# Four groups of work moved in the mixer's order, and two waits split by 128 rows, in a one-core decoder layer

## The chip, the cores and the metric

The kernel runs on one core of a Trainium2 chip. The metric is the time of one execution on the device in microseconds; the time of the kernel before is the median of three runs.

## The reference

One decoder layer is computed for 512 prompt tokens and 8 x 4 sample tokens with shared weights, all in float32 (D = 1024, T = 544 tokens in all). The part that the change touches is the mixer:

```python
h = rmsnorm(x, norm_mix);  proj = h @ w_in          # u | z | gate_a | gate_b
y_a, pool_new = pool_mixer(u, ...)                  # trailing means of 2, 4, 8, 16 rows, then pool_mix
zm = z + (z of the token before - z) * mu           # r, k, v, wd, ad, gd are columns of zm
a = sigmoid(a0 + ad @ a2);  g = sigmoid(gd) @ g2
kk = k * k_k / max(norm of k * k_k over a head, 1e-12)
S = S * w + (S @ -kk) (kk * a)^T + v k^T;  o = S @ r    # per token, 8 heads of 64 x 64
y_b = (group_norm(o) * ln_w + ln_b + bonus) * g
merged = sigmoid(gate_a) * (y_a @ w_branch_a) + sigmoid(gate_b) * (y_b @ w_branch_b)
x = x + merged @ w_out
```

After it come a mixture of 32 experts (top 2 of one of 4 groups), an embedding gate and the last norm.

## The kernel before

Everything is written per engine by hand, with semaphores. In the mixer activations lie with channels on the 128 partitions and the 544 tokens along the free dimension, in blocks of 128 channels. Most of the work of TensorE is a list, `plan`, of groups; `group(n)` (matmuls on L984) computes one block of 128 channels for 544 tokens into the PSUM pair `PB[n % 2]`, as two halves of 272 tokens. The profile records each matmul of these groups as two instructions, so a group with eight 128-row products (z, u, ga, gb) has 32 records, one with four (ba, bb) 16, and one with a single product (lw, la, nrm, bon, mix, mean, var, g2) 4. With two PSUM pairs, group n can begin only when the product of group n - 2 has been taken out, by ScalarE (third field "a" in the plan) or VectorE ("v"). Each engine runs through its own instructions in the order written.

The order before is: the z groups 12 and 13 (low-rank inputs), z 4 to 7 (k); four lw groups (decay), four la groups (rate); four nrm groups (norms of the keys); u 0, z 0, u 1, z 1 and so on to z 3 (pool inputs and r); z 8 to 11 (v). Then the first triangle pass (L1011, 8 chunks of small products, 128 recorded matmuls), four bon groups, four mix groups, and eight pairs ga, ba. After it come the chunked recurrence and the sample tokens, gb 0 to 2, four mean groups, gb 3, four var groups, gb 4 to 7, four g2 groups, eight bb groups, and w_out (L1227, `project`).

What the steps of the prediction touch:

- A z product is taken by ScalarE (L536) into one of two buffers, then mixed with its shifted self by VectorE (`lerp`, L701 to L704).
- ScalarE squares the four blocks of k (`square_k`, L513) ahead of taking lw 0; each needs its lerp. It takes the lw and la products with Sigmoid (L550), the nrm products with Sqrt (L553), u with Copy (L558). A change between Sigmoid, Sqrt and Exp shows as ACT_TABLE_LOAD.
- VectorE takes the norms, floors and inverts them (L721 to L723); ScalarE waits for that before its exponentials (L519), which stand behind taking z 1.
- In the triangle pass the chunks use two PSUM banks in turn, so chunk c waits until VectorE has masked chunk c - 2 (L766). The pass waits for VectorE's four bonus terms (L747); the masks stand on VectorE behind lerp 11. GpSimd, behind the last mask, stores the triangles to memory and loads them back; VectorE then inverts them in a long loop beside the ga and ba groups.
- VectorE takes the bon products (L770).
- Output squares: behind taking gb 3 (L607) ScalarE squares the four output blocks (L635), each once VectorE has taken its mean, and then takes the var products with Sqrt (L637).
- bb 0 waits until VectorE has taken all four g2 products (L862). w_out waits until VectorE has written all eight blocks of `merged` (L867 and L869).
- Weights of z, u, ga, gb, ba and bb come on SyncE's queue (L351) into a ring of five, in the order of the plan, each when the group that used its slot is done. SyncE loads expert weights from L1435 on: the first two pairs once all of `merged` is written, the third after five stores of normed rows, and those of pair 3 and later when the products of three pairs before are done.

Of the kernel before, what the change touches and what calls it, by code (L numbers as in the profile page):

```python
# [7 lines left out]
ALU = mybir.AluOpType  # L8
# [3 lines left out]
P = 128  # L12
D = 1024
KD = D // P
# [110 lines left out]
def mixer(nc, a, o, arena, PB, PQ, bank, kept, shared):  # L125
# [76 lines left out]
    plan += [("z", 12, "a"), ("z", 13, "a")]  # L202
    plan += [("z", 4 + j, "a") for j in range(J)]
    plan += [("lw", j, "a") for j in range(J)] + [("la", j, "a") for j in range(J)]
    plan += [("nrm", j, "a") for j in range(J)]
    for j in range(J):
        plan += [("u", j, "a"), ("z", j, "a")]
    plan += [("z", 8 + j, "a") for j in range(J)]
    N0 = len(plan)
# [281 lines left out]
    def scalar(act):  # L491
# [35 lines left out]
        for n, (kind, i, eng) in enumerate(plan):  # L527
            if n == N1:
                break
            if eng != "a":  # L530
                continue
            if kind == "z":
                if zpos[i] >= 2:
                    act.wait_ge(shift_mixed, zpos[i] - 1)
                act.wait_ge(product_ready, n + 1)
                nc.scalar.activation(half(zx[:, zpos[i] % 2, 1:1 + T]), big(n), ACT.Copy).then_inc(act_took_product, 1)  # L536
                if i == 1:
                    take_exponentials()
                if zpos[i] == 1:
                    act.wait_ge(shift_mixed, 1)  # L540
                    nc.scalar.activation(twa[0:64, :], twa[0:64, :], ACT.Tanh).then_inc(tanh_ready, 1)
                    act.wait_ge(shift_mixed, 2)
                    nc.scalar.activation(sgd[:, :], sgd[:, :], ACT.Sigmoid).then_inc(gate_sigmoid_ready, 1)
            if kind in ("lw", "la"):
                if (kind, i) == ("lw", 0):
                    for j in range(J):
                        square_k(j)
                act.wait_ge(product_ready, n + 1)
                dst, b = (SG, W0) if kind == "lw" else (A, A0)
                nc.scalar.activation(half(dst[:, i, :]), big(n), ACT.Sigmoid, bias=vec[:, b + i:b + i + 1]).then_inc(act_took_product, 1)  # L550
            if kind == "nrm":
                act.wait_ge(product_ready, n + 1)
                nc.scalar.activation(half(NR[:, i, :]), big(n), ACT.Sqrt).then_inc(act_took_product, 1)  # L553
            if kind == "u":
                if i:
                    act.wait_ge(pooled_ready, i)
                act.wait_ge(product_ready, n + 1)
                nc.scalar.activation(half(ux[:, 15:15 + T]), big(n), ACT.Copy).then_inc(act_took_product, 1)  # L558
            if kind == "ga":
                if i >= 2:  # L560
                    act.wait_ge(dve_took_product, taken(index["ba", i - 2]))
                act.wait_ge(product_ready, n + 1)
                nc.scalar.activation(half(sga[:, i % 2, :]), big(n), ACT.Sigmoid).then_inc(act_took_product, 1)  # L563
# [61 lines left out]
        for n in range(N1 + 3, len(plan)):  # L625
            kind, i, eng = plan[n]
            if eng != "a":
                continue
            if kind == "gb":
                take_gate(n)  # L630
            if kind == "var":
                if i == 0:
                    for j in range(J):
                        act.wait_ge(dve_took_product, taken(index["mean", j]))
                        nc.scalar.activation(SQ[j], OT[:, j, :], ACT.Square).then_inc(output_squares_ready, 1)  # L635
                act.wait_ge(product_ready, n + 1)
                nc.scalar.activation(half(SQ[i]), big(n), ACT.Sqrt, bias=c_("eps")).then_inc(act_took_product, 1)  # L637

# [10 lines left out]
    def vector(dve):  # L649
# [95 lines left out]
        v.tensor_tensor(ARs[:, :, 1, :], R[:, :, NPR:T], CS[:, :, NPR:T], ALU.mult)  # L745
        for j in range(J):
            v.scalar_tensor_tensor(KQ[:, j, :], R[:, j, :], vec[:, RKW + j:RKW + j + 1], K[:, j, :], ALU.mult, ALU.mult).then_inc(bonus_terms_ready, 1)  # L747
        for i in (8, 9, 10, 11):
            lerp(i)

        def take_mix(g):
            n = index["mix", g]
# [6 lines left out]
            dve.wait_ge(product_ready, n + 1)  # L759
            v.tensor_tensor(half(merged[:, m, :]), big(n), half(sga[:, m % 2, :]), ALU.mult).then_inc(dve_took_product, 1)  # L760

        strict = c_("gmask")[:, 0:64]
        for c in range(C):
            dve.wait_ge(pass1_products, c + 1)
            g = bank[4 + c % 2][:, 0:256].rearrange("p (j t) -> p j t", j=J)
            v.tensor_tensor(GM[:, c * J:(c + 1) * J, :], g, strict.unsqueeze(1).to_broadcast([P, J, 64]), ALU.mult).then_inc(pass1_masked, 1)  # L766
        for j in range(J):
            n = index["bon", j]
            dve.wait_ge(product_ready, n + 1)
# [158 lines left out]
    def tensor(pe):  # L928
# [12 lines left out]
        def group(n):  # L941
            kind, i, _ = plan[n]
            if n >= 2:
                took(pe, n - 2)
            u = unit_of(kind, i)
            if u is not None:
                pe.wait_ge(weights_loaded[u % NU], 16 * (u // NU + 1))
            if kind in ("z", "u", "ga", "gb"):
                wt = ring[:, u % NU, :].rearrange("p (k m) -> p k m", k=KD)
                ops = [(wt[:, k, :], hT[:, k, :]) for k in range(KD)]  # L950
            if kind in ("ba", "bb"):
                wt = ring[:, u % NU, :].rearrange("p (k m) -> p k m", k=4)
                rhs = pooled if kind == "ba" else OT
                if (kind, i) == ("ba", 0):
                    pe.wait_ge(dve_took_product, taken(index["mix", 3]))
                if (kind, i) == ("bb", 0):
                    took(pe, index["g2", J - 1])
                ops = [(wt[:, k, (i % 2) * P:(i % 2) * P + P], rhs[:, k, :]) for k in range(J)]
            if kind in ("lw", "la"):
                pe.wait_ge(tanh_ready, 1)  # L960
                pe.wait_ge(zeros_written, 4)
                pe.wait_ge(low_rank_loaded, 48)
                ops = [((w2z if kind == "lw" else a2z)[:, i * P:(i + 1) * P], twa[:, :])]
            if kind == "nrm":
                pe.wait_ge(key_squares_ready, i + 1)
                ops = [(pair, NR[:, i, :])]
            if kind == "mix":
                pe.wait_ge(pool_mix_loaded, 16)
                pe.wait_ge(pooled_ready, i + 1)
                ops = [(mixw[:, i, :], pooled[:, i, :])]  # L970
            if kind == "bon":
                pe.wait_ge(bonus_terms_ready, i + 1)
                ops = [(pair, KQ[:, i, :])]
            if kind == "mean":
                pe.wait_ge(chunk_output_taken, C + 1)
                ops = [(pairmean, OT[:, i, :])]
            if kind == "var":
                pe.wait_ge(output_squares_ready, i + 1)
                ops = [(pairmean, SQ[i])]
            if kind == "g2":  # L980
                ops = [(g2w[:, i * P:(i + 1) * P], sgd[:, :])]
            for h in range(2):
                for k, (w, x) in enumerate(ops):
                    last = pe.matmul(PB[n % 2][:, h, 0:HT], w, x[:, h * HT:(h + 1) * HT], start=(k == 0), stop=(k == len(ops) - 1))  # L984
            last.then_inc(product_ready, 1)

        for n in range(N0):
            if n == 1:
# [7 lines left out]
            if plan[n][:2] == ("lw", 0):  # L996
                pe.wait_ge(pool_state_loaded, 16)
                pe.wait_ge(small_taken, SMALL["vectors"])
                for g in range(J):
                    last = pe.transpose(bank[4][:, g * 120:(g + 1) * 120], pl_in[:, g * P:(g + 1) * P], ident[0:120, 0:120])  # L1000
                last.then_inc(small_turned, 1)
            group(n)

        pe.wait_ge(small_taken, SMALL["pool_state"])
        pe.wait_ge(bonus_terms_ready, J)
        for c in range(C):
            if c >= 2:
                pe.wait_ge(pass1_masked, c - 1)
            for h in range(H):
                j, rows_q = h // 2, slice(64 * (h % 2), 64 * (h % 2) + 64)  # L1010
                last = pe.matmul(bank[4 + c % 2][rows_q, j * 64:j * 64 + 64], BKp[rows_q, j, c, 1, :], ARp[rows_q, j, c, 0, :], start=True, stop=True)  # L1011
            last.then_inc(pass1_products, 1)

        for n in range(N0, N1):
            group(n)
# [199 lines left out]
            last.then_inc(states_turned, 1)  # L1215
        for n in range(N1 + 3, len(plan)):
            group(n)
        pe.wait_ge(merged_ready, KD)
        pe.wait_ge(w_out_loaded, 16)
        pe.wait_ge(states_turned_taken, WT_N)  # L1220

        def project(g):
            n, q = g // 2, g % 2
            if g >= 4:
                pe.wait_ge(x1_ready, g - 3)
            for k in range(KD):
                last = pe.matmul(bank[4 + g % 4], merged[:, k, n * P:n * P + P], WO[:, k, 512 * q:512 * q + 512], start=(k == 0), stop=(k == KD - 1))  # L1227
            last.then_inc(w_out_product, 1)

# [865 lines left out]
```

## Time and profile before

| what | value |
|---|---|
| median of 3 runs | 929.97 us (929.72 to 930.95) |
| the profiled execution, its own time | 931.19 us |
| its span, first to last instruction | 929.4 us |
| TensorE busy in the span | 827.6 us (89%) |
| mean granted clock of TensorE | 0.944 of full speed |

The times in the profile are counted from the span's start. An entry of a timeline or a chain stands at its start, with its duration behind it. An idle time in brackets is the time that the engine did nothing before the entry, and the arrow names what ended it. PE is TensorE's matmuls, PEld its weight loads, DVE VectorE, ACT ScalarE, POOL GpSimd, SPq SyncE's queue.

### The profile page before, as it was taken

How to read it: one execution, taken by the hardware profiler on the slowest of the kernel's cores; microseconds unless marked ns; L12 is line 12 of the kernel's file. 1: busy time of each engine (PE TensorE's matmuls, PEld its weight loads, DVE VectorE, ACT ScalarE, POOL GpSimd, SP SyncE). 2: the span in 40 equal slices, each digit the busy share in tenths (PEclk: the TensorE clock that was granted, in tenths of full speed). 3: DMA queues.
4: the chain of work that ended last, by engine and by line, in shares of the span. 5: the costliest groups of instructions: out<-in, count | busy, mean ns of one | idle time of the engine just before them, and what ended most of it. 6: DMA issues, size and time to landing. Idle time of an engine off the chain costs nothing.

```text
span 929.4 us, 10982 instructions
## 1 busy us (share of the span) xinstructions
PE 827.6 (89%) x4638; PEld 527.4 (57%) x4638; DVE 328.7 (35%) x543; ACT 158.8 (17%) x287; POOL 117.1 (13%) x154
## 2 busy tenths in 40 slices
PE   4998999999998988999999993699988879789996
PEld 3886888788886877467784552243333323234442
DVE  4126775489102423518231227221110101105423
ACT  3215141100003320023001011011110010113322
POOL 0000556100300040300000000201101010011100
PEclk9999999999998998799999996599998999989998
DMA  9220222212421020132718626299999999977010
GB/s 264 75 68 24 79 80 69 68 47 75 136 72 45 2 58 14 28 70 64 301 28 361 272 89 250 93 384 421 420 420 419 421 420 421 420 286 285 23 45 28
DMA packets 71757, 165.99 MB, mean 179 GB/s; under 512 B 7834, under 2 KB 48102, under 8 KB 59413
## 3 DMA queue, kind: packets, MB, share of 16 engines
q1 hardware_dynamic: 65661, 151.52, 43.2%
q0 software_dynamic: 6048, 13.77, 5.0%
q8 instruction: 37, 0.61, 0.3%
q14 instruction: 11, 0.09, 0.0%
HBM read 155.41 MB, written 17.90 MB: 186 GB/s over the span
## 4 chain that ended last, share of the span: by engine, by line
PE 84%; issue 5%; DVE 5%; ACT 3%; DMA 1%; POOL 1%; SPq 0%; POOLq 0%; DVEq 0%; ACTq 0%
PE PB L984 37%; PE PB L1889 14%; PE PQ L1897 6%; PE PQ L1997 6%; PE PQ L1227 6%; PE PB L1882 2%; PE PB L1971 2%; PE PQ L1053 1%; PE PQ L1201 1%; DMA arena<-in_x_prompt 1%; PE PB L1172 1%; PE PQ L1233 1%; PE PB L1252 1%; PE PB L1912 1%; PE PB L1118 1%
## 5 line engine op out<-in xcount | busy, mean ns | idle before, releaser
L984 PE MATMUL PB<-arena 128*128 128x272 f32 x1472 | 348.5, 399 | 6.7 <-ACT arena L550 1.8
L984 PEld LDWEIGHTS PB<-arena 128*128 128x128 f32 x1472 | 280.7, 193 | 71.5 <-ACT arena L550 3.7
L1889 PE MATMUL PB<-arena 128*64 128x512 f32 x512 | 129.5, 664 | 27.8 <-issue 25.6
L1889 PEld LDWEIGHTS PB<-arena 128*64 128x64 f32 x512 | 44.4, 151 | 101.6 <-issue 101.0
L1780 DVE TENSOR_TENSOR arena<-arena,PB 128x256 f32<-128x256 f32 x16 | 6.7, 421 | 198.4 <-ACT arena L1584 198.4
L1897 PE MATMUL PQ<-arena 128*64 128x512 f32 x256 | 58.4, 598 | 1.1 <-ACT arena L1588 1.1
L1227 PE MATMUL PQ<-arena 128*128 128x512 f32 x128 | 56.2, 594 | 1.6 <-DVE arena L869 1.6
L1997 PE MATMUL PQ<-arena 128*128 128x512 f32 x128 | 56.4, 594 | 1.1 <-DVE arena L1688 1.1
L1513 POOL DMA_INDIRECT yd<-arena,idxT x16 | 16.0, 1001 | 209.5 <-ACT arena L1595 199.6
L1997 PEld LDWEIGHTS PQ<-arena 128*128 128x128 f32 x128 | 23.8, 190 | 29.9 <-issue 29.8
L1227 PEld LDWEIGHTS PQ<-arena 128*128 128x128 f32 x128 | 23.9, 190 | 29.8 <-issue 27.7
L1509 POOL DMA_INDIRECT arena<-hd,idxT x16 | 16.4, 1024 | 184.2 <-issue 182.1
L1897 PEld LDWEIGHTS PQ<-arena 128*64 128x64 f32 x256 | 17.5, 136 | 30.5 <-issue 28.8
L1584 ACT ACTIVATE arena<-PB 128x256 f32<-128x256 f32 x16 | 6.1, 383 | 163.8 <-PE PB L1889 163.8
L1882 PEld LDWEIGHTS PB<-cst,arena 128*128 128x128 f32 x128 | 16.1, 195 | 18.0 <-issue 18.0
L876 DVE TENSOR_TENSOR arena<-arena,PQ 128x512 f32<-128x512 f32 (+1 forms) x10 | 6.9, 686 | 51.6 <-PE PQ L1227 49.0
L701 DVE COPY arena<-arena 128x9 f32<-128x9 f32 x14 | 4.4, 314 | 57.2 <-ACT arena L536 57.1
L1882 PE MATMUL PB<-cst,arena 128*128 128x128 f32 x128 | 19.3, 296 | 5.7 <-DMA arena<-hd,idxT 5.7
L536 ACT ACTIVATE arena<-PB 128x544 f32<-128x544 f32 x14 | 8.8, 625 | 89.1 <-PE PB L984 76.0
L784 DVE TENSOR_TENSOR arena<-arena 128x1 f32<-128x1 f32 (+30 forms) x31 | 23.1, 746 | 1.8 <-DMA arena<-mmd 0.8
L1775 DVE TENSOR_TENSOR arena<-PB,gffn 128x512 f32<-128x512 f32 x32 | 20.5, 681 | 7.4 <-PE PB L1882 7.4
L563 ACT ACTIVATE arena<-PB 128x544 f32<-128x544 f32 x8 | 5.0, 623 | 94.6 <-PE PB L984 94.6
(335 smaller groups left out, 810.7 us busy)
## 6 DMA issues: line engine op xcount, KB each, us to landing
arena<-in_expert_gate SPq DMA_DIRECT2D x16, 2048.0 KB, 27.2
arena<-in_expert_up SPq DMA_DIRECT2D x16, 2048.0 KB, 33.0
arena<-in_expert_down SPq DMA_DIRECT2D x16, 2048.0 KB, 33.0
arena<-in_w_in SPq DMA_DIRECT2D x34, 512.0 KB, 4.1
arena<-in_x_prompt SPq DMA_DIRECT2D x8, 512.0 KB, 11.3
arena<-in_w_out SPq DMA_DIRECT2D x1, 4096.0 KB, 13.5
hd<-arena SPq DMA_DIRECT2D x8, 512.0 KB, 3.6
arena<-in_w_ple_gate SPq DMA_DIRECT2D x2, 2048.0 KB, 11.4
```

The lines of the kernel that those rows point to most:

```text
L784: link(v.tensor_tensor(tm, XTi[:, 0:t, 0:t], MT[:, 0:t, t].unsqueeze(1).to_broadcast([P, t, t]), ALU.mult))
L984: last = pe.matmul(PB[n % 2][:, h, 0:HT], w, x[:, h * HT:(h + 1) * HT], start=(k == 0), stop=(k == len(ops) - 1))
L1053: last = pe.matmul(bank[4 + q][:, j * 128:j * 128 + 128], BK[rows_q, j, c * 128:(c + 1) * 128], AR[rows_q, j, c * 128:(c + 1) * 128], star ...
L1227: last = pe.matmul(bank[4 + g % 4], merged[:, k, n * P:n * P + P], WO[:, k, 512 * q:512 * q + 512], start=(k == 0), stop=(k == KD - 1))
L1509: pool.indirect_dma_start(xg[x], None, hd, bass.IndirectOffsetOnAxis(ap=index, axis=0), bounds_check=2 * T - 1, oob_is_err=False).then_inc ...
L1513: pool.indirect_dma_start(yd, bass.IndirectOffsetOnAxis(ap=index, axis=0), yb[x], None, bounds_check=2 * T - 1, oob_is_err=False).then_inc ...
L1775: ins = v.tensor_tensor(xgT[b % 2][:, 4 * h:4 * h + 4, :], bank[h].rearrange("p (k t) -> p k t", k=4), bc(gffn[:, 4 * h:4 * h + 4].unsquee ...
L1882: last = pe.transpose(bank[k // 4][:, (k % 4) * P:(k % 4) * P + P], xg[b % NG][:, k:D:KD], ident)
L1889: last = pe.matmul(bank[2][64 * e:64 * e + 64, :].rearrange("p (q f) -> p q f", q=2), xgT[x][:, k, 64 * e:64 * e + 64], gu, start=(k == 0) ...
L1897: last = pe.matmul(bank[4 + 2 * x + q][64 * e:64 * e + 64, :], hidT[x][:, k, 64 * e:64 * e + 64], dn[:, k, 512 * q:512 * q + 512], start=( ...
L1971: last = pe.matmul(projected(g), pT[:, k, n * P:n * P + P], wproj[:, k, 512 * q:512 * q + 512], start=(k == 0), stop=(k == 1))
L1997: last = pe.matmul(bank[4 + g % 4], hTn[:, k, n * P:n * P + P], WG[:, k, 512 * (g % 2):512 * (g % 2) + 512], start=(k == 0), stop=(k == KD ...
```

## The change

The group u 0 moves from behind the nrm groups to ahead of them. ScalarE squares a block of k ahead of each la product instead of all four ahead of lw 0, and runs one small Sqrt on `ss` behind la 3. The triangle pass moves on TensorE from behind z 11 to ahead of z 10, its masks on VectorE from behind lerp 11 to behind lerp 9. The output squares move ahead of taking gb 3. In bb 0, and in the first w_out product, each 128-row product waits only for its own block.

```diff
-    plan += [("nrm", j, "a") for j in range(J)]
-    for j in range(J):
+    plan += [("u", 0, "a")] + [("nrm", j, "a") for j in range(J)] + [("z", 0, "a")]
+    for j in range(1, J):
         plan += [("u", j, "a"), ("z", j, "a")]
...
             if kind in ("lw", "la"):
-                if (kind, i) == ("lw", 0):
-                    for j in range(J):
-                        square_k(j)
+                if kind == "la":
+                    square_k(i)
...
+                if (kind, i) == ("la", J - 1):
+                    nc.scalar.activation(ss[:, :], ss[:, :], ACT.Sqrt).then_inc(table_warm, 1)
...
             if kind == "gb":
-                take_gate(n)
-            if kind == "var":
-                if i == 0:
+                if i == 3:
                     for j in range(J):
                         act.wait_ge(dve_took_product, taken(index["mean", j]))
                         nc.scalar.activation(SQ[j], OT[:, j, :], ACT.Square).then_inc(output_squares_ready, 1)
+                take_gate(n)
+            if kind == "var":
...
-        for i in (8, 9, 10, 11):
-            lerp(i)
+        lerp(8)
+        lerp(9)
+        strict = c_("gmask")[:, 0:64]
+        for c in range(C):
+            dve.wait_ge(pass1_products, c + 1)
+            g = bank[4 + c % 2][:, 0:256].rearrange("p (j t) -> p j t", j=J)
+            v.tensor_tensor(GM[:, c * J:(c + 1) * J, :], g, strict.unsqueeze(1).to_broadcast([P, J, 64]), ALU.mult).then_inc(pass1_masked, 1)
+        lerp(10)
+        lerp(11)
...
-                if (kind, i) == ("bb", 0):
-                    took(pe, index["g2", J - 1])
...
                 for k, (w, x) in enumerate(ops):
+                    if (kind, i, h) == ("bb", 0, 0):
+                        took(pe, index["g2", k])
...
         for n in range(N0):
...
+            if plan[n][:2] == ("z", 10):
+                first_triangles()
             group(n)
...
-        pe.wait_ge(merged_ready, KD)
...
             for k in range(KD):
+                if g == 0:
+                    pe.wait_ge(merged_ready, k + 1)
```

`first_triangles` holds the lines of the pass unchanged, with both of its waits; the old places of the pass and of the masks are gone.

## Rows read from the trace of the kernel before

**Rows 1.** The page, part 4: the chain that ended last, by engine.

```profile
PE 84%; issue 5%; DVE 5%; ACT 3%; DMA 1%; POOL 1%; SPq 0%; POOLq 0%; DVEq 0%; ACTq 0%
```

**Rows 2.** Waits of TensorE, 20 to 490 us (total, times, longest in us).

```profile
PE PQ L1011 <- DVE arena L766: 2.1, 1, 2.1
...
PE PB L984 <- ACT arena L550: 1.8, 1, 1.8
...
PE PB L984 <- ACT arena L637: 1.5, 1, 1.5
PE PB L984 <- ACT arena L635: 1.3, 1, 1.3
...
PE PB L984 <- DVE arena L862: 0.9, 1, 0.9
...
PE PB L984 <- ACT arena L553: 0.8, 1, 0.8
```

**Rows 3.** Timeline from the first lw group until u 0 is taken.

```profile
69.38 2.01 PE L984 MATMUL PB<-arena 128*128 128x272 f32 x8
69.75 2.82 ACT L513 ACTIVATE arena<-arena 128x544 f32<-128x544 f32 x4
...
73.22 8.07 PE L984 MATMUL PB<-arena 128*128 128x272 f32 x32 [1.83 <-ACT arena L550]
...
79.33 0.71 ACT L550 ACTIVATE arena<-PB,arena 128x544 f32<-128x544 f32 x1 [0.20 <-PE PB L984]
80.07 1.28 ACT L553 ACT_TABLE_LOAD   x1
...
81.36 1.14 ACT L553 ACTIVATE arena<-PB 128x544 f32<-128x544 f32 x2
...
91.57 0.63 ACT L558 ACTIVATE arena<-PB 128x544 f32<-128x544 f32 x1 [6.77 <-PE PB L984]
```

**Rows 4.** Timeline of the inverse norms, and of the exponentials that wait for them.

```profile
88.95 1.29 DVE L721 TENSOR_SCALAR arena<-arena 128x2176 f32<-128x2176 f32 x1
...
104.06 2.42 DVE L723 SCALAR_TENSOR_TENSOR arena<-arena 128x2176 f32<-128x2176 f32 x1
...
114.28 1.28 ACT L519 ACT_TABLE_LOAD   x1
```

**Rows 5.** Timeline around z 9 and z 11.

```profile
149.79 3.28 DVE L747 SCALAR_TENSOR_TENSOR arena<-arena 128x544 f32<-128x544 f32 x4
...
157.63 0.63 ACT L536 ACTIVATE arena<-PB 128x544 f32<-128x544 f32 x1 [6.71 <-PE PB L984]
...
172.30 0.62 ACT L536 ACTIVATE arena<-PB 128x544 f32<-128x544 f32 x1 [6.71 <-PE PB L984]
...
174.89 0.76 DVE L766 TENSOR_TENSOR arena<-PQ,arena 128x256 f32<-128x256 f32 x2
...
181.24 0.72 DVE L770 TENSOR_TENSOR arena<-PB,arena 128x544 f32<-128x544 f32 x1 [0.68 <-PE PB L984]
```

**Rows 6.** The chain in the triangle pass.

```profile
175.37 1.19 PE PQ L1011 x32
...
176.58 3.51 PE PQ L1011 x64
```

**Rows 7.** Stretches: us, busy of PE, PEld, DVE, ACT, POOL, granted clock, DMA, GB/s.

```profile
175.40:180.10 4.70, 4.68 (x97) 4.43 (x97) 2.36 (x6) 0.00 (x0) 0.00 (x0) 0.64 0.01 3
180.10:188.00 7.90, 7.90 (x32) 5.56 (x33) 5.58 (x8) 0.00 (x0) 4.01 (x5) 1.00 0.33 68
...
417.00:422.00 5.00, 2.21 (x9) 1.57 (x10) 0.15 (x1) 4.97 (x8) 0.00 (x0) 1.00 0.32 107
```

**Rows 8.** The chain between gb 3 and the var groups.

```profile
417.61 2.18 ACT arena L635 x4
```

**Rows 9.** The page, part 5: the w_out products.

```profile
L1227 PE MATMUL PQ<-arena 128*128 128x512 f32 x128 | 56.2, 594 | 1.6 <-DVE arena L869 1.6
```

**Rows 10.** Waits of SyncE's queue, 480 to 830 us.

```profile
SPq L1435 <- PE PB L1889: 82.5, 10, 36.2
```

More of the change, by code:

```diff
@@ L760, in take_ba @@
             v.tensor_tensor(half(merged[:, m, :]), big(n), half(sga[:, m % 2, :]), ALU.mult).then_inc(dve_took_product, 1)
[L762 to L766, printed above, removed]
         for j in range(J):
@@ L983, in group, with first_triangles @@
                 for k, (w, x) in enumerate(ops):
+                    if (kind, i, h) == ("bb", 0, 0):
+                        took(pe, index["g2", k])
                     last = pe.matmul(PB[n % 2][:, h, 0:HT], w, x[:, h * HT:(h + 1) * HT], start=(k == 0), stop=(k == len(ops) - 1))
             last.then_inc(product_ready, 1)
+        def first_triangles():
+            pe.wait_ge(small_taken, SMALL["pool_state"])
+            pe.wait_ge(bonus_terms_ready, J)
+            for c in range(C):
+                if c >= 2:
+                    pe.wait_ge(pass1_masked, c - 1)
+                for h in range(H):
+                    j, rows_q = h // 2, slice(64 * (h % 2), 64 * (h % 2) + 64)
+                    last = pe.matmul(bank[4 + c % 2][rows_q, j * 64:j * 64 + 64], BKp[rows_q, j, c, 1, :], ARp[rows_q, j, c, 0, :], start=True, stop=True)
+                last.then_inc(pass1_products, 1)
         for n in range(N0):
@@ L1001, in tensor @@
                 last.then_inc(small_turned, 1)
+            if plan[n][:2] == ("z", 10):
+                first_triangles()
             group(n)
[L1004 to L1012, printed above, removed]
         for n in range(N0, N1):
```

## The prediction

> **What bounds the kernel now.** I read the chain that ended last first: TensorE holds 84% of it [rows 1]. So an edit is worth what it takes out of TensorE's idle time, plus what it changes in the granted clock. The second view is the list of TensorE's waits in the mixer [rows 2]. Six of them stand at the places that the change touches: two in the lw and nrm groups (1.8 and 0.8 us), one in the triangle pass (2.1), two at the var groups (1.3 and 1.5), one at bb 0 (0.9). The wait ahead of w_out, 1.6, stands in the row of its matmuls [rows 9]. Together they are 10.0 us, 1.1% of the span: the most that these edits can give, apart from the clock.
>
> Behind w_out the expert weights keep the DMA queue busy. From pair 3 on each load waits for gate and up products of TensorE, the longest time 36.2 us [rows 10]. So that stream begins when TensorE gets there, and what the mixer saves should move everything behind it forward by as much.
>
> **lw, la, nrm and u 0.** Before, lw 0 and lw 1 take 2.01 us, 1.0 per group, and then TensorE waits 1.83 us, because ScalarE does the four squares (2.82 us) ahead of taking lw 0; near the end it waits 0.8 us (0.75 by the chain's gaps) for a table load. From the start of lw 0 at 69.38 to the taking of u 0 at 91.57 it is 22.2 us for twelve small groups and u 0 [rows 3]. A group with 32 records takes 6.71 + 0.62 = 7.33 us, by the time from one taking to the next [rows 5].
>
> After: TensorE goes through lw 0 to la 1 at 1.0 each, to 75.4, since ScalarE's 0.71 per product [rows 3] is shorter. From la 0 on ScalarE has a square (2.82 / 4 = 0.7) and a taking (0.71) for each, 1.4 us in place of 1.0. Beginning at 74.1, when lw 3 is taken, it is done with la 0 at 75.5, la 1 at 76.9, la 2 at 78.3. Group n waits for n - 2, so la 2 starts at 75.6, la 3 at 77.0, u 0 at 78.4. u 0 ends at 85.7; the four nrm groups end at 89.7, where TensorE stood at 91.5 before. The small Sqrt with its load runs from 79.7 to about 81.2, under u 0. Gain: 1.8 to 2.0, taken as **-1.9**. Bounds: at best both waits go (1.83 + 0.75 = 2.6); at worst all 2.82 of squares are exposed in place of 1.83, less the 0.75, a loss of 0.2. I take the value that the two queues give when followed step by step.
>
> The table load is priced by its row: it starts at 80.07, takes 1.28, and the Sqrt behind it starts at 81.36, so nothing else is paid [rows 3]. The Trainium skill (ScalarE: Activation LUTs, What ACT_TABLE_LOAD costs) states 1283 ns for the load and some 1380 ns of drain, 2.66 us for a switch; by that page hiding it under u 0 would be worth up to 1.4 more, an estimate, and the sum 6.6. The trace agrees on the load and shows no drain behind it, so the row decides.
>
> What becomes late here: the norms, taken at about 90.3 and not before VectorE wants them at 88.95. The inverse then ends near 107.8 instead of 106.5, while ScalarE wants it at 114.28 [rows 4] less 1.9. Some 4.5 us of slack are left, so this costs nothing. u 0 reaches GpSimd earlier. The order of the weight loads stays as it is.
>
> **The triangle pass.** Before, behind z 11: ScalarE takes the product at 172.30, lerp 11 ends when the first mask starts, 174.89 [rows 5], and chunk 2 starts at 175.37 [rows 6]. That is 3.1 us, of which two chunks fill 1; the recorded wait is 2.1 [rows 2]. After, the pass stands behind z 9, and on VectorE the masks stand behind lerp 9. lerp 9 needs the taking of z 9, which begins when TensorE has ended z 9. So the same chain, taking, lerp, mask, stands between z 9 and chunk 2, with the same lengths. VectorE isn't late for it or early: its bonus terms end at 153.07, z 9 is taken at 157.63 [rows 5]. The bonus terms are thus no new wait. The move leaves this wait whole: **0**. A gain of up to 2.1 is excluded by the order on VectorE.
>
> But the pass has covered something: VectorE's lerp 11. Now the bon groups follow z 11 at once. VectorE is in lerp 11 until 2.6 us behind the taking of z 11, and then takes bon 0 in 0.72 [rows 5], so bon 2 can start 3.4 us behind z 11. bon 0 and bon 1 fill 2.0 of it: the eight bon and mix groups, 32 records, take 7.90 us, 1.0 each [rows 7]. The loss is **+1.4**. Bounds: 0, if lerp 11 is no longer waited for; 3.1, a whole second wait as at the pass. The steps give 1.4. Queued behind the masks on VectorE are lerp 10 and 11; lerp 10's product comes 7.33 us behind the pass, so it isn't delayed. GpSimd's four stores and the load of the triangles go out two z groups earlier (14.7 us); the queue is idle there, and VectorE's long loop starts no later.
>
> **Output squares.** Four squares of 2.18 us in the chain [rows 8] go from behind taking gb 3 to under gb 3, a 7.33 us group, once the means are taken. What remains behind gb 3 is its taking, the table load and var 0. **-2.2**. Bounds: 1.3, the wait put down to L635 alone, and 2.8, both waits [rows 2]. If gb 3 were no cover, the squares would be paid ahead of taking it, and nothing gained.
>
> **bb 0.** Three 128-row products of the first half run while g2 3 is taken: six records of 7.33 / 32 = 0.23 are 1.4 us, more than the wait of 0.9. **-0.9**; bounds 0 and 0.9. **w_out.** Seven products, 14 records of 56.2 / 128 = 0.44, are 6 us against a wait of 1.6 [rows 9]. **-1.6**; bounds 0 and 1.6. The waits added in both are met when TensorE comes to them, except the last.
>
> **Sum.** -1.9 + 0 + 1.4 - 2.2 - 0.9 - 1.6 = -5.2 us. Against the profiled execution that is 931.19 - 5.2 = 926.0 (span 929.4 to 924.2). That execution was 1.2 above the median; against the median it is 929.97 - 5.2 = **924.8**.
>
> **The rivals.**
> *A second stretch at the lower clock.* Behind the wait in the pass the granted clock was 0.64 on average from 175.4 to 180.1, a mix of 1.2 and 2.4 GHz, and back at 1.00 in the bon and mix groups [rows 7]. 64 matmuls took 3.51 us where 32 took 1.19, so 1.1 us were lost [rows 6]. Now there are two gaps, 15 us apart. If the new one at bon 2 brings such a stretch too: 925.9. Against it: the waits at the var groups are 2.8 us together [rows 2], longer than the 1.4 here, and the clock stayed at 1.00 in their stretch [rows 7]. Chance 0.14.
> *The pass escapes the lower clock at its new place.* 923.7. Nothing in the order of work speaks for it; chance 0.14.
> *The expert stream keeps its start.* Its first pairs begin when `merged` is whole, which w_out's 1.6 doesn't move. If that set the end, 926.4. The waits on TensorE's products [rows 10] speak against it. Chance 0.08.
> *ScalarE's two moves give nothing*, because their squares turn out exposed at the new places: 924.8 + 1.9 + 2.2 = 928.9. Chance 0.08.
> *Slower: the bon and mix groups fall to the lower clock.* These eight small groups, with a gap ahead of them and short waits between, take 7.90 us at full clock [rows 7]. At 1.2 GHz they take twice that, +7.9: 924.8 + 7.9 = 932.7. It decides once more than 7.1 of the 7.9 are lost, so nearly the whole stretch must run at the lower level. Today's short waits there leave the clock at 1.00. Chance 0.04. The Trainium skill (TensorE: Matmul & The Clock Gate, A second HAM failure mode: psum-queue depth-cycling) tells of a kernel that cycles through PSUM banks and idles a little between groups, and whose clock goes down and up again; by that rule this stretch would fall, and the trace of before does not show it there.
>
> **How the numbers follow.** My forecast has what is left, 0.52. A measurement of this kernel can tell about 0.2%, 1.9 us, from no change, so faster is below 928.1. The forecast, the two clock cases and the stream's are faster, 0.88; the case of ScalarE's moves is within, 0.08; the last is slower, 0.04. The range: at its low end the best bounds of the first and third edit (0.7 and 0.6 more) with the escaped clock (1.1), 924.8 - 2.4, about 922.3; at its high end the stream's case with the second clock stretch, 926.4 + 1.1 = 927.5. Left out are the last two rivals and little else.
>
> **What would show it.** In the profile after: no squares ahead of the first lw product, and no table load between la 3 and the norms; TensorE done with the nrm groups some 1.9 us earlier. A wait of about 2.1 at L1011, now near 158, on VectorE's mask. A new wait of about 1.4 at the third bon group, on L770. No wait on L635 at the var groups, and the one on L637 still there. None at bb 0 on L862 or at L1227 on L869. The exponentials behind the taking of z 1, not behind VectorE's inverse. Wrong would be: chunk 2 of the pass starting at once, no wait at bon 2, a granted clock below 1 in the bon and mix groups, or the stretch from the first expert product to the end longer than before by as much as the mixer saves.

## The result, and the profile after

The changed kernel took 928.28 us, the median of 22 runs (922.80 to 934.38), against 933.42 us for the kernel before, now also over 22 runs (929.04 to 937.89). The ratio is 0.9949, with an interval of 0.9931 to 0.9967: half a per cent faster. The forecast, 924.8 over its base of 929.97, is a ratio of 0.9944. But 928.28 lies 0.8 us above the top of the stated range, and the base itself has moved: more runs of the same kernel put it 3.5 us higher than the three known ahead. The difference of these two medians, 5.1 us, is close to the 5.2 forecast; further runs of the same two kernels, below, gave 1.1 and 3.6 us, so that closeness is partly luck.

The profiled execution after took 929.21 us with a span of 927.4. First the waits of TensorE, 20 to 490 us, as in [rows 2].

```profile
PE PQ L998 <- DVE arena L755: 2.1, 1, 2.1
...
PE PB L987 <- DVE arena L773: 1.5, 1, 1.5
...
PE PB L987 <- ACT arena L638: 0.8, 1, 0.8
```

The triangle pass (now L998) still waits 2.1 us for its first mask; 1.5 us on the bon taking (L773) are new; at the var groups only the Sqrt (L638) is left of two waits, at 0.8. Those at lw 2, at the norms, at bb 0 and at w_out are gone from the list. In the timeline the first groups look like this:

```profile
69.24 0.71 ACT L549 ACTIVATE arena<-PB,arena 128x544 f32<-128x544 f32 x1 [0.65 <-PE PB L987]
...
72.75 0.74 ACT L513 ACTIVATE arena<-arena 128x544 f32<-128x544 f32 x1
...
73.39 0.70 ACT L549 ACTIVATE arena<-PB,arena 128x544 f32<-128x544 f32 x1
...
76.63 8.09 PEld L987 LDWEIGHTS PB<-arena 128*128 128x128 f32 x36 [0.48 <-ACT arena L549]
77.09 0.72 ACT L549 ACTIVATE arena<-PB,arena 128x544 f32<-128x544 f32 x1
77.83 1.28 ACT L551 ACT_TABLE_LOAD   x1
79.13 0.21 ACT L551 ACTIVATE ss<-ss 128x5 f32<-128x5 f32 x1
84.27 0.62 ACT L559 ACTIVATE arena<-PB 128x544 f32<-128x544 f32 x1 [4.93 <-PE PB L987]
...
88.72 1.31 DVE L722 TENSOR_SCALAR arena<-arena 128x2176 f32<-128x2176 f32 x1 [1.83 <-ACT arena L554]
```

ScalarE takes lw 0 as soon as it is there. A square and a taking come every 1.24 us from la 0 on (72.75, 73.39), less than the 1.44 of the two durations, because consecutive instructions overlap. The table is loaded at 77.83, while u 0 runs from 76.6 to 84.2. VectorE waits for the norms, 1.83 us, and starts on them at 88.72; in the run of before it was 88.95 [rows 4]. This execution was already 1.26 us ahead at the taking of z 7 (67.96 against 69.22), where no edit has acted yet, so counted from there VectorE starts 1.0 us later than before.

Behind z 9 and z 11 the chain that ended last reads:

```profile
154.12 0.63 ACT arena L536
...
155.89 0.80 DVE arena L705
...
156.71 0.43 DVE arena L755
157.19 0.71 PE PQ L998 x16
...
175.72 0.63 ACT arena L536
...
177.49 0.80 DVE arena L705
...
178.31 0.73 DVE arena L773
```

In the pass the taking of z 9 (154.12), the last step of lerp 9 (155.89) and the first mask (156.71) stand one behind the other, and chunk 2 starts at 157.19, 3.07 us behind the taking; it was 175.37 - 172.30 = 3.07 at the old place [rows 5, 6]. The second such chain, taking of z 11, lerp 11, taking of bon 0, is new. At the later places the chain holds little but TensorE:

```profile
420.26 0.62 ACT arena L608
420.89 0.02 issue
420.91 1.28 ACT L638
...
422.20 0.72 ACT arena L638
...
422.97 64.99 PE PB L987 x280
487.96 4.29 PE PQ L1234 x10
```

The four squares [rows 8] are out of it, and from var 2 to the first w_out product there is one unbroken piece of TensorE's work.

So each edit acted where it was meant to, and still the span is only 2.0 us shorter than the one shown before. The two profiles lose the rest in a stretch whose work for TensorE the change does not touch, from the taking of ga 7 to that of gb 3: off-diagonal products, recurrence, sample tokens. (The four squares now run on ScalarE near its end, but the taking of gb 3 at 420.26 still follows TensorE's matmuls, which end at 420.24.) The busy times by stretch (length, busy of PE, PEld, DVE, ACT, POOL, granted clock, DMA share, GB/s), first of the kernel before:

```profile
273.17:416.99 143.82, 128.10 (x1648) 101.14 (x1646) 46.46 (x88) 31.96 (x68) 21.66 (x25) 0.91 0.15 35
```

and after the change:

```profile
154.12:204.18 50.06, 46.35 (x310) 37.62 (x309) 31.20 (x73) 3.78 (x6) 4.02 (x5) 1.00 0.23 64
179.10:185.30 6.20, 6.20 (x26) 4.48 (x27) 4.36 (x6) 0.00 (x0) 0.00 (x0) 1.00 0.00 0
...
270.24:420.26 150.02, 134.62 (x1649) 107.15 (x1648) 46.47 (x88) 34.71 (x71) 21.42 (x25) 0.85 0.14 34
```

The same matmuls but for one record, 6.2 us longer, at a granted clock of 0.85 in place of 0.91. The other two lines: from z 9 to ga 1 the clock was 1.00 this time, in the pass and in the bon and mix groups.

### The profile page after: what moved, and what is told of

The parts are those of the page before. It is cut to its first block, busy times and chain, and to the rows that moved or that the text cites. A ratio compares the mean times of both kernels' runs of the same rounds, so it can differ in the third digit from the quotient of the medians.

```text
span 927.4 us, 10983 instructions
## 1 busy us (share of the span) xinstructions
PE 832.2 (90%) x4638; PEld 531.1 (57%) x4638; DVE 330.2 (36%) x543; ACT 159.3 (17%) x288; POOL 122.4 (13%) x154
## 4 chain that ended last, share of the span: by engine, by line
PE 85%; issue 5%; DVE 5%; ACT 3%; DMA 1%; POOL 0%; SPq 0%; POOLq 0%; ACTq 0%; DVEq 0%
PE PB L987 37%; PE PB L1896 14%; PE PQ L1904 6%; PE PQ L2004 6%; PE PQ L1234 6%; PE PB L1889 2%; PE PB L1978 2%; PE PQ L1059 1%; PE PB L1178 1%; PE PQ L1207 1%; PE PQ L1240 1%; PE PB L1259 1%; DMA arena<-in_x_prompt 1%; PE PB L1919 1%; PE PB L1100 1%
## 5 line engine op out<-in xcount | busy, mean ns | idle before, releaser
L536 ACT ACTIVATE arena<-PB 128x544 f32<-128x544 f32 x14 | 8.8, 625 | 95.5 <-PE PB L987 82.7
L1601 ACT ACTIVATE arena<-PQ 128x512 f32<-128x512 f32 x16 | 9.6, 597 | 67.0 <-PE PQ L1904 67.0
```

The costliest lines, as they stand in the source:

```text
L1601: A_(yb[b % 2][:, 0:512], bank[4 + 2 * (b % 2)], ACT.Copy)
```

## The experiments

Two theories stood against each other. **The terms are right**: each edit moves its own stretch by about what was summed, and the total differs because each execution is granted its own clock in stretches without an edit. Or **the change itself lowers the clock** later on, so that its gain is partly given back. The rivals on single terms were that the waits in the pass and at bon 2 are for something else than a lerp, that the norms come too late, and that the expert stream swallows what w_out saves.

All stretches below run from one taking to another in one profiled execution of each kernel, so that a change of the clock elsewhere does not enter. The granted clock of the stretch is in brackets; where there is none it was 1.00.

| kernel | z 7 to z 0 | z 9 to ga 1 | ga 1 to ga 7 | gb 3 to gb 4 | ga 7 to gb 3 |
|---|---|---|---|---|---|
| before | 29.75 | 49.48 (0.97) | 66.06 | 14.51 | 143.82 (0.91) |
| before_copy | 29.74 | 49.41 (0.97) | 66.06 | 14.51 | 149.44 (0.85) |
| lw_only | 27.50 | 49.52 (0.97) | 66.06 | 14.51 | 142.98 (0.90) |
| tail_only | 29.74 | 49.49 (0.97) | 66.06 | 12.33 | 149.60 (0.85) |
| pass_only | 29.74 | 51.17 (0.97) | 66.06 | 14.50 | 150.16 (0.85) |
| after | 27.50 | 50.06 (1.00) | 66.06 | 12.34 | 150.02 (0.85) |
| repeat | 27.50 | 51.26 (0.97) | 66.06 | 12.33 | 145.43 (0.88) |
| repeat2 | 27.50 | 51.30 (0.97) | 66.06 | 12.33 | 150.45 (0.85) |
| pass_back | 27.51 | 48.32 (1.00) | 66.06 | 12.33 | 145.14 (0.88) |
| pass_back2 | 27.51 | 49.45 (0.97) | 66.06 | 12.33 | 148.23 (0.86) |
| masks_first | 27.50 | 48.10 (1.00) | 66.06 | 12.33 | 147.66 (0.87) |
| ga_cover | 27.50 | 50.23 (0.97) | 67.94 | 12.33 | 147.16 (0.87) |
| masks_first_ga | 27.50 | 47.10 (1.00) | 67.95 | 12.33 | 145.64 (0.88) |
| masks_first_ga2 | 27.50 | 47.10 (1.00) | 67.96 | 12.33 | 144.45 (0.88) |

And the times, with the ratio to the runs of the kernel before that were taken in the same series, and the mean granted clock over all runs of a kernel. The rows of one series end with its runs of the kernel before:

| kernel | runs | median us | ratio (95%) | mean clock |
|---|---|---|---|---|
| after | 22 | 928.28 | 0.9949 (0.9931 to 0.9967) | 0.9389 |
| before, same series | 22 | 933.42 | 1 | not on record |
| repeat | 12 | 931.09 | 0.9987 (0.9964 to 1.0010) | 0.9364 |
| pass_back | 12 | 924.76 | 0.9913 (0.9887 to 0.9940) | 0.9415 |
| masks_first | 10 | 924.58 | 0.9907 (0.9876 to 0.9937) | 0.9423 |
| masks_first_ga | 6 | 924.00 | 0.9909 (0.9875 to 0.9943) | 0.9430 |
| before, same series | 27 | 932.23 | 1 | 0.9411 |
| before_copy | 12 | 932.52 | 0.9999 (0.9976 to 1.0023) | 0.9415 |
| repeat2 | 12 | 929.73 | 0.9965 (0.9946 to 0.9984) | 0.9367 |
| lw_only | 12 | 927.88 | 0.9951 (0.9933 to 0.9968) | 0.9440 |
| tail_only | 12 | 928.97 | 0.9945 (0.9919 to 0.9972) | 0.9394 |
| before, same series | 35 | 933.31 | 1 | 0.9413 |
| pass_only | 12 | 935.95 | 1.0022 (1.0000 to 1.0044) | 0.9416 |
| ga_cover | 8 | 927.35 | 0.9941 (0.9917 to 0.9965) | 0.9406 |
| masks_first_ga2 | 6 | 923.79 | 0.9907 (0.9884 to 0.9929) | 0.9415 |
| pass_back2 | 6 | 926.78 | 0.9932 (0.9910 to 0.9954) | 0.9377 |
| before, same series | 19 | 932.96 | 1 | 0.9413 |

**The same programs again.** `repeat` and `repeat2` are the changed kernel, `before_copy` the kernel before, with nothing edited.

> The changed kernel as it is, to see what one program shows twice. Theory (the terms are right, and what moves the time from run to run is the granted clock in stretches that the change does not touch): from the taking of z 9 to the taking of ga 1 again 50.1 us, waits of 2.1 at L998 and 1.5 on L773 again; between the off-diagonal products and gb 3 (270 to 408 us) the granted clock and the time differ from those of the first profile by one or more us; time 4 to 6 us under the kernel before. Rival (the change itself lowers the clock in the recurrence): that stretch takes as long as in the first profile of the changed kernel, 3 to 6 us longer than before the change, in this profile too.

> The kernel before, unchanged, to see what the comparison gives for no change and where its clock falls in a second profile. Theory (the untouched stretch between the last ga group and gb 3 sets the spread): ratio 1.000 within its interval; from the taking of ga 7 to that of gb 3 not 143.8 us again but 145 to 149, with more time at the lower clock than the 27 us of the first profile; from the taking of z 9 to that of ga 1 49.5 with a stretch at the lower clock in the pass, 48.3 without. Rival (the kernel before keeps a higher clock there, and the change lowers it): 143 to 145 us with 24 to 31 us at the lower clock again.

> The changed kernel once more, beside the three others. Theory (the change is worth 5 us at the same clock, and its runs differ by the clock that they are granted): 3 to 6 us under the kernel before in this call, and at the same mean granted clock 5; from the taking of ga 7 to that of gb 3 145 to 150 us. Rival (the change lowers the clock and so is worth 1 to 2 us on this chip): 0 to 2.5 us under the kernel before, at a mean granted clock 0.004 lower.

`before_copy` settles the stretch. The rows of two executions of that one program are the one shown above, 143.82 at 0.91, and this:

```profile
273.30:422.74 149.44, 134.69 (x1648) 106.87 (x1646) 46.47 (x88) 32.08 (x67) 21.49 (x25) 0.85 0.14 34
```

So the 5 to 6 us come and go without any edit, and the execution on which the sum was built had one of the shortest of these stretches (the table's 142.98 to 150.45). A smaller part of the spread lies ahead of all edits: the taking of z 7 stands at 67.96 to 70.37 us in the 14 profiles. The times show the same: among the 22 runs of the changed kernel the fastest, 922.80 us, had a mean clock of 0.947, and one of 932.81 had 0.931; straight lines through the runs of one kernel give 0.46 to 0.62 us for each 0.001 in the four sets of 19 runs or more, and 0.13 to 0.86 in the smaller ones. The kernel before against itself came out at 0.9999, with an interval of a quarter of a per cent to each side.

The changed kernel itself is not as uniform: 0.9949, 0.9987 and 0.9965 in three series. In the last two its mean clock was 0.005 lower than that of the kernel before; in the first, where the clocks of the kernel before are not on record, it was 0.9389, against 0.941 of the kernel before in every other series. At 0.55 us for each 0.001, an estimate from the lines above, repeat's mean of 930.6 us becomes 928.0 at the clock of the kernel before (mean 932.9), and repeat2's 930.4 becomes 927.9 (against 933.4): 4.9 and 5.5 us faster at equal clock. As measured they are 2.3 and 3.0 us faster by the means, so repeat missed its 4 to 6, and repeat2 lies at the lower end of its 3 to 6, with the lower clock that its rival named. Whether the change does that to the clock was the next question.

**The pass at its old place, and the pass alone.**

```diff
-        lerp(8); lerp(9); <eight masks>; lerp(10); lerp(11)
+        lerp(8); lerp(9); lerp(10); lerp(11); <eight masks>
...
-            if plan[n][:2] == ("z", 10):
-                first_triangles()
             group(n)
+        first_triangles()
```

That is pass_back, on the changed kernel; pass_only is the opposite edit on the kernel before.

> The triangle pass and its masks stand at their old place behind z 11, the other edits stay. Theory (the move of the pass is a loss of 1.4 us, a second wait for a lerp): no wait on the bon taking; from the taking of z 9 to the taking of ga 1 49.5 us as before the change, with a stretch at the lower clock in the pass, or 48.4 without one; time 1 to 1.5 us under the changed kernel. Rival (the move gained, by the clock or by covered work): this stretch is 50.5 us or more and the time is above that of the changed kernel.

> The kernel before with the move of the triangle pass alone. Theory (the two waits of the moved pass cost 1.75 us where they stand, and beside it the whole run gets a lower mean granted clock, 0.937 to 0.939 against 0.941): from the taking of z 9 to that of ga 1 51.3 us, or 50.1 without a stretch at the lower clock in the pass; time 2 to 5 us above the kernel before, mean clock 0.003 to 0.005 lower. Rival (the lower clock of the changed kernel's runs is chance, or belongs to another edit): time 1 to 2 us above, mean clock within 0.0015 of the kernel before.

> The changed kernel without the move of the pass, once more beside the others. Theory: as the first time, 7 to 8.5 us under the kernel before, mean clock 0.941 to 0.943, so that the move costs more than its 1.75 us. Rival (the first time was a lucky draw): 5 to 6 us under, mean clock 0.937 to 0.939.

The move of the pass is a loss. At the same mean clock in the stretch it costs 50.06 - 48.32 = 1.74 us (clock 1.00) or 51.30 - 49.45 = 1.85 and 51.17 - 49.48 = 1.69 (0.97). pass_only's time agrees, 2.2 us slower by mean (935.4 against 933.2), but its ratio's interval begins at 1.0000, so the time by itself does not show it. Its mean clock, 0.9416, is that of the kernel before, while pass_back2, without the move, had 0.9377. With that the theory that the move lowers the clock of the whole run falls: the rival on pass_only was right. By medians pass_back lay 7.5 us below the kernel before, at that kernel's mean clock (0.9415 against 0.9411), and the second time 6.2, at 0.9377; its three other edits come to 7.3 by stretches.

**The order of the masks, and a cover for lerp 11.** The first edit moves the masks ahead of lerp 9, the second puts ga 0, which ScalarE takes, ahead of the bon groups. masks_first has the first, ga_cover the second, masks_first_ga both, each on the changed kernel.

```diff
-        lerp(9)
         <eight masks>
+        lerp(9)
...
+    plan += [("ga", 0, "a")]
     plan += [("bon", j, "v") for j in range(J)]
     plan += [("mix", g, "v") for g in range(J)]
     for m in range(KD):
-        plan += [("ga", m, "a"), ("ba", m, "v")]
+        plan += ([("ga", m, "a")] if m else []) + [("ba", m, "v")]
```

> The pass stays ahead of z 10, but its masks stand ahead of lerp 9 on VectorE. Theory (the wait of 2.1 us in the pass is lerp 9 ahead of the masks and nothing else): that wait falls to 0.5 us or less, the 1.5 us at bon 2 stay; from the taking of z 9 to the taking of ga 1 47.5 to 48 us; time 2 us under the changed kernel. Rival (the wait is for something else, such as PSUM or the bonus terms, or returns as a wait of z 11 or of the bon groups for a later lerp): 49.5 us or more.

> As masks_first, and the group ga 0, which ScalarE takes, stands between z 11 and bon 0 to cover lerp 11. Theory: both waits go; from the taking of z 9 to the taking of ga 1 46 to 46.5 us; time 3.5 us under the changed kernel, about 9 under the kernel before. Rival (the wait at bon 2 is the PSUM pair or the pace of VectorE's takings, not lerp 11): 47.5 us or more, with a wait of 1 us or more still on L773.

> The changed kernel with ga 0 between z 11 and bon 0; the masks stay behind lerp 9, so the wait in the pass stays and the one at bon 2 goes. Theory (the two gaps together lower the clock): from the taking of z 9 to that of ga 1 1.0 us less than in the changed kernel with the same clock in the pass, mean clock back at 0.941, time 3 us under the changed kernel. Rival (the gap in the pass alone does it, since taking only that one out restored the clock): 1.0 us less there, mean clock still 0.937 to 0.939, time 1 us under the changed kernel.

> The version without either wait once more, as it had the fewest runs. Theory: 47.1 us from the taking of z 9 to that of ga 1; time 7.5 to 9.5 us under the kernel before, mean clock 0.941 to 0.944. Rival (its few runs were a lucky draw): 5 to 7 us under.

With the masks first, the wait in the pass is gone, and the stretch is 1.96 us shorter than after the change at the same clock (48.10 against 50.06). That is for the place ahead of z 10. Against the old place behind z 11 it is 0.2 us (48.10 against pass_back's 48.32, both at 1.00). In the timeline of masks_first mask 0 runs 0.6 us behind the taking of z 9, and behind the masks the weight loads idle for 0.27 us at most:

```profile
156.33 0.62 ACT L536 ACTIVATE arena<-PB 128x544 f32<-128x544 f32 x1 [6.71 <-PE PB L987]
156.96 0.82 DVE L754 TENSOR_TENSOR arena<-PQ,arena 128x256 f32<-128x256 f32 x2 [2.35 <-PE PQ L998]
157.44 1.01 PEld L998 LDWEIGHTS PQ<-arena 64*64 64x64 f32 x32 [0.27 <-DVE arena L754]
...
160.93 1.21 PEld L987 LDWEIGHTS PB<-arena 128*128 128x128 f32 x6
```

So that wait was lerp 9 and nothing else. The lower clock in the pass was absent as well: the three profiles with the masks first keep 1.00 from z 9 to ga 1, while nine of the eleven with the wait had 0.97 there, which costs 1.1 to 1.2 us at either place of the pass (49.45 against 48.32, and 51.26 or 51.30 against 50.06). Three profiles are few.

With ga 0 as a cover the wait at bon 2 goes as well, but the stretch to ga 1 shortens by 1.0 (47.10) and 1.1 us (ga_cover, 50.23 against 51.3), not by 1.5. The waits of TensorE in masks_first_ga, 20 to 270 us, say why:

```profile
PE PB L988 <- DVE arena L769: 1.2, 2, 0.8
...
PE PB L988 <- DVE arena L763: 0.4, 1, 0.4
```

L769 is VectorE's taking of ba products. With ga 0 done ahead of time the ba groups come earlier, and VectorE, in its long inversion loop, takes two of them late. And the cost goes on behind ga 1, which the first of these stretches does not show: from ga 1 to ga 7 the three kernels with the cover take 67.94 to 67.96 us, all others 66.06. In masks_first_ga the takings of ga 1 and ga 7 stand here:

```profile
202.08 0.62 ACT L565 ACTIVATE arena<-PB 128x544 f32<-128x544 f32 x1 [19.56 <-PE PB L988]
...
270.03 0.62 ACT L565 ACTIVATE arena<-PB 128x544 f32<-128x544 f32 x1 [10.38 <-PE PB L988]
```

So the cover is a loss of 0.9 us: from z 9 to ga 7 it is 115.05 us with it and 114.16 without (masks_first), at a clock of 1.00 in both. The wait at bon 2 has only moved to the ba groups. The expectation for masks_first_ga, 46 to 46.5 us to ga 1 and 3.5 us under the changed kernel, missed in its stretch, and its second part rested on a gain that is not there: by the stretch to ga 7 masks_first_ga is 1.1 us ahead of the changed kernel at equal clock, masks_first 2.0. The times do not tell the three versions at the head apart: masks_first has 0.9907, masks_first_ga 0.9909 and 0.9907, pass_back 0.9913 and 0.9932, with intervals of 0.2 to 0.4% to each side. On ga_cover neither clock theory was borne out alone: its mean clock was 0.9406, close to the first theory's 0.941, and its time, 927.35, lies 0.9 us under the lowest median of the changed kernel and 3.7 under the highest.

**The other edits alone.** lw_only is the kernel before with the hunks of the plan and of ScalarE up to la 3; tail_only has the squares ahead of gb 3 and the two split waits.

> The kernel before with the first edit alone: u 0 ahead of the norms, a square ahead of each la product, the small Sqrt. Theory: from the taking of z 7 to that of z 0 27.5 us against 29.75 before, nothing else moves; time 2 us under the kernel before. Rival (the norms arrive too late for VectorE, and the exponentials pay): from the taking of z 0 to that of z 9 longer than before the change by a microsecond or more.

> The kernel before with the squares ahead of gb 3 and the two split waits alone. Theory: from the taking of gb 3 to that of gb 4 12.3 us against 14.5; bb 0 1.0 us and the first w_out product 1.9 us earlier behind what comes ahead of them; no expert load later for it; time 5 us under the kernel before. Rival (the expert weights set the end, so what is saved at w_out is lost): from the first w_out taking to the end 1.5 us longer than before, time 3.5 us under it.

lw_only: 29.75 becomes 27.50, in every kernel with the edit. From z 0 to z 9 it is 58.7 us in both, so the later norms cost nothing. In its profile VectorE waits 1.8 us for them, as after the change. Its time is 5 us lower, more than the 2.25 us of its stretch; its mean clock, 0.944, was the highest of all kernels, which by the same 0.55 accounts for some 1.5 of it. The rest is not explained, and with intervals of 0.2% no single ratio here can hold a term of 2 us apart from the clock. tail_only: 14.51 becomes 12.33, and TensorE's chain from the var groups to w_out has no gap left. From the first taking of a w_out product to the end it took 430.9 us. That stretch is 431.4 to 433.1 in the four profiles without this edit and 430.4 to 432.7 in the ten with it, so it has not grown by the 1.5 us of the rival: the expert stream doesn't swallow what w_out saves. The time is 4.6 us lower by the means, of 5 expected, at a mean clock 0.002 below.

## Why the prediction missed, and where it held

**What bounds, and the edits as parts of TensorE's idle time:** held. The waits named in [rows 2, 9] went or, at the var groups, shrank to 0.8 us, but for the one in the pass, and the sum of the stretches follows them.

**lw, la, nrm, u 0:** -1.9 forecast, -2.25 measured from z 7 to z 0. ScalarE's pairs of square and taking overlap, 1.24 us in place of the 1.4 reckoned. The wait for the norms, as forecast, is VectorE's and is covered: its inverse ended at 106.27, and ScalarE's exponentials began with their table load at 110.77, the 4.5 us of slack that were forecast. One sign, "no table load between la 3 and the norms", was worded against the prediction's own step: the load stands there, under u 0, as the step says. The table load cost its 1.28 us under u 0: the Sqrt on `ss` began at 79.13, 1.30 behind the load's start. By the longer price of the Trainium skill (ScalarE: Activation LUTs, What ACT_TABLE_LOAD costs) it would begin at about 80.5, an estimate. The trace does not agree with that price here either.

**The triangle pass:** 0 + 1.4 forecast, +1.7 to +1.85 measured at equal clock. Both halves of the mechanism held: the wait for the first mask is as long as it was, 2.1 us, and lerp 11 is now waited for in front of bon 2, 1.5 us. The loss was undersized by some 0.3 (the prediction's own 2.6 + 0.72 gives 3.3 and not the 3.4 it goes on with, so its steps come to 1.3). masks_first shows that the wait in the pass is lerp 9. For lerp 11 ga_cover shows that the wait at bon 2 goes when ga 0 stands there, which agrees with the chain above but would also follow from more time for whatever VectorE does.

**Output squares:** -2.2 forecast, -2.18 measured. **bb 0:** -0.9 forecast. From the taking of g2 3 to that of bb 0 it is 457.40 to 462.28 before and 458.50 to 462.40 after: -0.98. **w_out:** -1.6 forecast. From the taking of bb 7 to that of the first w_out product it is 487.95 to 496.75 before, 488.07 to 494.96 after: -1.91; a little more than the wait of 1.6 that was given as its bound; bb 0, too, is just outside its bound of 0.9. Why each saves more than its wait was not traced.

**The sum:** -5.2 forecast; -2.25 + 1.75 - 2.18 - 0.98 - 1.91 = -5.6 by stretches. That it comes so near is partly luck: the first and the last term saved 0.35 and 0.3 more than reckoned, and the pass cost 0.35 more.

**The step that failed is the last one, from the sum to a time and a range.** I set -5.2 against 929.97, the median of three runs that lay within 1.2 us of each other, and took that closeness for the kernel's own spread. The same program has since run from 929.0 to 939.3, median 932.2 to 933.4 by series; the three were low. And the range reckoned with the clock in the pass and in the bon and mix groups alone, 1.1 us to either side, while the stretch from ga 7 to gb 3, with its many small products and waits, moved by as much as 7.5 us between profiles with the granted clock (142.98 to 150.45), 5.6 of it in one unchanged program. It stood in the page before: the clock of 0.944 and the slices with 9s broken by lower digits. The range had no term for it (and its low end, 924.8 - 2.4, is 922.4 and not 922.3, which decides nothing). Set against the runs of the same series, the forecast ratio of 0.9944 lies within the interval of the first, just outside that of the third (0.9946 to 0.9984), and clearly outside that of the second (0.9964 to 1.0010), where the clock was lowest.

**The rivals.** The pass escaped the lower clock in the first profile and met it in the next two, so with the wait in place nothing in the order of work decides that term. The second stretch at the lower clock, at bon 2, and the fall of the bon and mix groups showed in none of the profiles; in the first it was 1.00 from 179.1 to 185.3. The "short waits between" these groups, on which that rival stood, are not TensorE's matmuls': they were busy for 6.20 of these 6.20 us, as for 7.90 of 7.90 before [rows 7], and only the weight loads paused. The Trainium skill (TensorE: Matmul & The Clock Gate, A second HAM failure mode: psum-queue depth-cycling) tells of a kernel whose TensorE idles briefly between groups that cycle through PSUM, and whose clock goes down and up again. These eight groups kept the matmuls busy, so they are no test of that case.

**Open:** why the changed kernel's mean clock came out 0.005 below that of the kernel before in two series and, it seems, 0.002 in the first. The pass move alone doesn't do it (0.9416), the edits without it range from 0.938 to 0.944, and the versions that lack one or both of the two lerp waits but keep the move lay at 0.9406 or above. The runs don't tell a small effect of two gaps and four other edits together from chance between series: pass_back itself had 0.9415 in one and 0.9377 in the other. Until that is known the change is worth 5.6 us by its stretches, and 1 to 5 us of time by the three ratios.

## What to carry to other kernels

When work is moved ahead of another group, look at what it covered where it stood: the triangle pass hid one lerp behind z 11, met another behind z 9, and the move paid for both. An engine that runs in order waits for what stands ahead in the other engine's order, so the masks had to move ahead of lerp 9 with the pass, and then the move costs nothing and gives 0.2 us, instead of costing 1.7. A cover is judged at the end of all the work that it shifts: ga 0 shortened the stretch to ga 1 by 1.0 us and lengthened the next by 1.9. And before a change worth half a per cent is predicted as a time, learn the spread of the kernel from many runs, look for the stretches where the clock is low, and forecast a ratio: stretches between two takings, which agree within about 0.1 us from profile to profile at equal clock, resolved terms of 1 to 2 us where 12 runs of the whole could not.

## What the runs showed of the hardware that was not expected

One program, the kernel before, in the same stretch and with the same 1648 recorded matmuls, took 143.8 and 149.4 us, at granted clocks of 0.91 and 0.85, in two executions; over whole runs of the changed kernel 0.931 to 0.949 went with 932.8 to 924.1 us. Two instructions of ScalarE that don't wait for each other follow at 0.60 to 0.64 us though each lasts 0.71 to 0.74. And in each of the 14 profiles TensorE stands still for 1.3 to 3.0 us in the burst of 32x32 products behind the ga groups, with no semaphore that the profile shows it waiting for; the cause is not known.
